# Router logits of a two-layer encoder: router columns stationary, four contraction chunks in column groups, a fold matmul per tile

**Trace summary.** One profiled execution on the slowest core, in us unless ns is written; L12 is line 12 of the kernel. 1 busy time (PEld: TensorE's weight loads), 2 busy tenths in 40 slices (PEclk: granted clock), 3 DMA queues, 4 the chain that ended last, 5 costly groups with the idle time before them and its releaser, 6 DMA issues.

```text
span 1134.4 us, 13348 instructions
## 1 busy us (share of the span) xinstructions
PE 1044.8 (92%) x5134; PEld 457.3 (40%) x5134; DVE 259.8 (23%) x567; ACT 149.6 (13%) x262; POOL 11.4 (1%) x26
## 2 busy tenths in 40 slices
PE   6999989999999999999998789999999999999995
PEld 5998763333333333332232453333333333222331
DVE  2565853111111111111101641111111111111114
ACT  4645521000100010001001011001000100000001
POOL 1000000000000000000000000000000000000000
PEclk8999989999999999999999979999999999999998
DMA  9846594999999999999999998999999999999994
GB/s 289 274 148 233 214 387 157 373 422 421 422 421 421 422 423 422 421 422 422 421 421 418 415 380 338 410 422 422 421 422 422 421 422 422 422 422 422 422 421 180
DMA packets 74545, 430.57 MB, mean 380 GB/s; under 512 B 7997, under 2 KB 21613, under 8 KB 25362
## 3 DMA queue, kind: packets, MB, share of 16 engines
q1 hardware_dynamic: 72818, 424.32, 91.9%
q0 software_dynamic: 1696, 5.85, 1.5%
HBM read 429.08 MB, written 1.06 MB: 379 GB/s over the span
## 4 chain that ended last, share of the span: by engine, by line
PE 64%; DMA 25%; DVE 7%; issue 2%; ACT 1%; SPq 1%; DVEq 0%; POOL 0%; POOLq 0%
PE bank L831 42%; DMA ring<-w_up_dram 24%; PE bank L538 4%; PE bank L813 4%; PE bank L863 4%; PE bank L557 2%; PE bank L558 2%; PE bank L559 2%; DVE xT L1451 1%; PE bank L876 1%; DVE slot_r L1142 1%; SPq L432 1%; DMA ring<-w_in_dram 1%; DVE small L1331 1%; PE bank L552 1%
## 5 line engine op out<-in xcount | busy, mean ns | idle before, releaser
L831 PE MATMUL bank<-ring,arena 128*64 128x512 f32 x2048 | 454.9, 595 | 19.1 <-DMA ring<-w_up_dram 17.0
L831 PEld LDWEIGHTS bank<-ring,arena 128*64 128x64 f32 x2048 | 141.7, 137 | 327.3 <-issue 280.0
L831 PE MATMUL bank<-ring,xT 128*64 128x512 f32 x1024 | 226.8, 595 | 0.0
L1445 DVE TENSOR_TENSOR xT<-xT,bank 128x512 f32<-128x512 f32 x32 | 22.0, 688 | 503.2 <-PE bank L831 503.2
L831 PEld LDWEIGHTS bank<-ring,xT 128*64 128x64 f32 x1024 | 70.9, 137 | 133.1 <-issue 125.6
L863 PE MATMUL bank<-xT,arena 64*128 64x512 f32 x256 | 63.6, 615 | 28.7 <-DVE xT L1451 28.7
L939 ACT ACTIVATE arena<-bank 128x512 f32<-128x512 f32 (+2 forms) x67 | 32.9, 491 | 323.7 <-PE bank L813 287.3
L1103 ACT ACTIVATE xT<-bank 128x512 f32<-128x512 f32 x32 | 19.1, 597 | 395.2 <-PE bank L831 395.1
L1451 DVE COPY xT<-bank 128x512 f32<-128x512 f32 x32 | 22.1, 691 | 213.0 <-PE bank L831 213.0
L813 PE MATMUL bank<-x_sb,arena 128*64 128x512 f32 x272 | 64.2, 593 | 0.9 <-DVE arena L1398 0.9
L863 PEld LDWEIGHTS bank<-xT,arena 64*128 64x128 f32 x256 | 22.0, 186 | 72.0 <-DVE xT L1451 56.9
(11 more groups left out here) (187 smaller groups left out, 639.6 us busy)
## 6 DMA issues: line engine op xcount, KB each, us to landing
ring<-w_gate_dram SPq DMA_DIRECT2D x128, 1024.0 KB, 25.8
ring<-w_up_dram SPq DMA_DIRECT2D x128, 1024.0 KB, 25.9
ring<-w_down_dram SPq DMA_DIRECT2D x128, 1024.0 KB, 26.2
ring<-w_in_dram SPq DMA_DIRECT2D x12, 1024.0 KB, 10.7
ring<-w_out_mix_dram SPq DMA_DIRECT2D x4, 1024.0 KB, 4.8
ln_par<-ln_g_dram POOLq DMA_DIRECT2D x4, 512.0 KB, 6.6
ln_par<-ln_b_dram POOLq DMA_DIRECT2D x4, 512.0 KB, 7.3
x_sb<-x_dram SPq DMA_DIRECT2D x2, 512.0 KB, 4.0
```

The lines of the kernel that those rows point to most:

```text
L831: last = mm(dst[SLOTS * h:SLOTS * (h + 1), :], lhs[:, k % 4, SLOTS * (k // 4):SLOTS * (k // 4 + 1)], ring[:, slot, D * kk + HALF * h:D * k ...
L1445: v.tensor_tensor(hidden, silu_g, bank[5][:, :], ALU.mult).then_inc(h_ready, 1)
```

**Old kernel.**

| what | value |
|---|---|
| median of three runs | 1137.98 us |
| the profiled execution, own time | 1136.22 us |
| its span | 1134.4 us |
| PE busy | 1044.8 us (92%) |
| PEld busy | 457.3 us (40%) |
| DVE busy | 259.8 us (23%) |
| ACT busy | 149.6 us (13%) |
| HBM traffic over the span | 379 GB/s |
| chain that ended last: PE, DMA, DVE, ACT | 64%, 25%, 7%, 1% |
| of it the router matmuls, L876 | 1% |

**Reference program.**

```python
def grouped_moe(x, w_router, router_bias, w_gate, w_up, w_down):
    aff = jax.nn.sigmoid((xt @ w_router).astype(jnp.float32))     # xt: 256 x 1024, w_router: 1024 x 16
    sel = aff + router_bias
    ...                                                           # best group of 4, top 2 experts in it
    for e in range(N_EXPERTS):
        h = jax.nn.silu(xt @ w_gate[e]) * (xt @ w_up[e])
        y = y + gates[:, e:e + 1] * (h @ w_down[e])
```

**Patch.** The router's matrix is laid out on the host as 128 x 8 x 32, with zeros in the upper 16 columns of each chunk. For each tile a chunk of 32 router columns is stationary and the 128 tokens of `xT` are moving; chunk k goes to column group k % 4, that is to rows 32 (k % 4) to 32 (k % 4) + 31 of bank 5. So chunks k and k + 4 accumulate in the same rows. ScalarE copies the 128 x 128 partial sums to `parts` in SBUF, and one matmul a tile with the constant `fold` (1 where row mod 32 is the column) adds the four groups and brings tokens back onto partitions. The fold of tile 0 comes after the transposes of tile 1.

```diff
+def router_columns(w):
+    a = np.zeros((P, KD, 2 * NE), np.float32)
+    a[:, :, 0:NE] = np.asarray(w).reshape(KD, P, NE).transpose(1, 0, 2)
+    return a
...
+    c[:, C_FOLD:C_FOLD + NE] = s % (2 * NE) == np.arange(NE)[None, :]
...
-        router_w = cut(KD * NE).rearrange("p (k e) -> p k e", k=KD)
+        router_w = cut(KD * 2 * NE).rearrange("p (k e) -> p k e", k=KD)
...
+        parts = arena[:, 1280:1536].rearrange("p (t n) -> p t n", t=NT)
...
-            pool.dma_start(router_w, A["w_router"].rearrange("(k p) e -> p k e", p=P)).then_inc(tables_in, 16)
+            pool.dma_start(router_w, A["router_columns"]).then_inc(tables_in, 16)
...
             def route_and_run(layer, first_turn):
                 pe.wait_ge(tables_in, 64)
-                for t in range(NT):
-                    transpose_tile(t, (x_ready, 2 * NT * layer + t + 1))
-
-                    pe.wait_ge(T_act, (6, 7)[t] + 5 * layer)
-                    if t:
-                        pe.wait_ge(T_dve, 5 + 3 * layer)
+
+                def partial_logits(t):
+
                     for k in range(KD):
-                        last = mm(bank[4][:, NE * t:NE * (t + 1)], xT[:, k, P * t:P * (t + 1)], router_w[:, k, :],
-                                  start=k == 0, stop=k == KD - 1)
-                last.then_inc(logits_psum, 1)
+                        rows = slice(2 * NE * (k % 4), 2 * NE * (k % 4 + 1))
+                        last = mm(bank[5][rows, P * t:P * (t + 1)], router_w[:, k, :], xT[:, k, P * t:P * (t + 1)],
+                                  start=k < 4, stop=k >= 4)
+                    last.then_inc(parts_psum, 1)
+
+                def fold_logits(t):
+
+                    pe.wait_ge(parts_ready, NT * layer + t + 1)
+                    return mm(bank[4][:, NE * t:NE * (t + 1)], parts[:, t, :], fold, start=True, stop=True)
+
+                transpose_tile(0, (x_ready, 2 * NT * layer + 1))
+                pe.wait_ge(T_act, 6 + 5 * layer)
+                partial_logits(0)
+                transpose_tile(1, (x_ready, 2 * NT * layer + 2))
+                fold_logits(0)
+                pe.wait_ge(T_act, 7 + 5 * layer)
+                pe.wait_ge(T_dve, 5 + 3 * layer)
+                partial_logits(1)
+                fold_logits(1).then_inc(logits_psum, 1)
                 seed_residual(stop=True)
...
+            def copy_parts(i):
+                act.wait_ge(parts_psum, i + 1)
+                copy(parts[:, i % NT, :], bank[5][:, P * (i % NT):P * (i % NT + 1)]).then_inc(parts_ready, 1)
...
                 deviations(2 * layer, (1,))
+                copy_parts(NT * layer)
                 copy_transposed(1 + layer, (2,))
+                copy_parts(NT * layer + 1)
                 act.wait_ge(logits_psum, layer + 1)
                 fn(affinity.rearrange("p t e -> p (t e)"), bank[4][:, 0:2 * NE], ACT.Sigmoid).then_inc(aff_ready, 1)
```

More of the change, by code:

```diff
@@ L52 @@
 TURNS = NE // BODY
-SMALL = 640
+SMALL = 784
 NONE = 1000.0
@@ L145, in reached @@
     return max(P * s - POOL_REACH, 0), min(P * (s + 1) + POOL_REACH, TOKENS)
-C_IDENT, C_ALPHA, C_RANK, C_ONES, C_IOTA, C_EARLIER, C_WIDTH = 0, 128, 256, 384, 512, 640, 656
+C_IDENT, C_ALPHA, C_RANK, C_ONES, C_IOTA, C_EARLIER, C_FOLD, C_WIDTH = 0, 128, 256, 384, 512, 640, 656, 672
 M_CUM, M_REST, M_FLIP, M_WIDTH = 0, 512, 768, 896
@@ L224, in build @@
         ones = consts[:, C_ONES:C_ONES + P]
+        fold = consts[:, C_FOLD:C_FOLD + NE]
         iota_slots = consts[:, C_IOTA:C_IOTA + SLOTS]
@@ L353, in build @@
         var_ready, ln_sd, x_ready = sem("var_ready"), sem("ln_sd"), sem("x_ready")
+        parts_psum, parts_ready = sem("parts_psum"), sem("parts_ready")
         logits_psum, aff_ready, routed_ready, rank_psum, count_psum, rounds_ready = (sem(n) for n in ("logits_psum", "aff_ready", "routed_ready", "rank_psum", "count_psum", "rounds_ready"))
@@ L1486 @@
     arrays = {name: np.ascontiguousarray(inputs[name]) for name in NAMES}
+    arrays["router_columns"] = router_columns(arrays.pop("w_router"))
     arrays.update(constants())
```

**Effect.** Change in run time: -0.21%.

The changed kernel takes 1137.12 us (median of 20 runs, 1133.62 to 1139.57), the kernel before 1139.47 us in its 20 runs of the same comparison (1136.64 to 1142.84). The ratio is 0.9979, with a 95% interval of 0.9970 to 0.9988. That is 2.4 us less, between 1.4 and 3.4 us. The profiled execution took 1134.43 us, with a span of 1132.6 us, against 1136.22 and 1134.4 us.

What follows compares the result with a forecast made beforehand. The router was taken as bound on TensorE by loading 128 stationary columns, 0.225 us a pass at half clock. Gains of 2.0 us a layer, 4.0 in sum, less 1 us for the clock, gave 1135.0 us, range 1131.5 to 1139.0.

Steps and rivals of the forecast that it cites:

- 1.2 us a tile instead of 3.60: Router, both layers: if four column groups run side by side, a tile's sixteen passes take about 0.9 us plus fill.
- The rival case of the forecast: Router: groups don't overlap, a tile still takes 3.6 us, additions cost 1.6 us a layer: 1141 us; no chance of its own.
- its terms of 0.3, 0.4 and 0.8 us: Added on tile 1: ScalarE copy about 0.3 us, fold about 0.4, sigmoid's table load outlasting the fold by some 0.8.
- tile 0 gains 1.1 us, not 2.4: Router, tile 0: transposes of tile 1 wait for VectorE until 163.31 us, so they start 1.1 us earlier, not 2.4.
- The step that failed: Sigmoid's 1.28 us table load: exposed by some 0.8 us in layer 0, hidden in layer 1 by residual seeds ending after routing.
- a forecast of 2.0 in layer 0: Layer 0, router to first expert: tile 0's 1.1 us earlier start plus 0.9 us left of tile 1 wins 2.0 us.
- 2.0 in layer 1: Layer 1: TensorE gains about 1.7 us for tile 1 and 0.7 for tile 0, less what routing binds: 2.0 us.
- The earlier first expert: Both layers: the expert weight ring is full before the first expert, the stream restarts earlier, and the 4.0 us gain stays.
- The deduction for the clock: Whole kernel: 1 us taken off for gaps in TensorE's work, after which the clock may return later.

**Why the prediction was right, and where a step of it was not.**

The forecast was 1135.0 us from 1137.98, 3 us less, in a range of 1131.5 to 1139.0. Measured were a ratio of 0.9979 (0.9970 to 0.9988), 2.4 us less, and 1137.12 us. Of the 2.1 us between 1135.0 and 1137.12, 1.5 us is that the kernel before stood at 1139.47 us in this comparison and not at 1137.98. The size of the gain came out near because errors offset each other, as told below.

**The main cause: the router's sixteen passes a tile, three times shorter at the same clock because four column groups run side by side.** The forecast was 1.2 us a tile instead of 3.60. Measured: 1.08 us at half clock and 0.64 us at full. With the same narrow weight loads but all chunks in one column group a tile took 3.48 us at half clock and 1.91 at full, no less to speak of than the old form's 3.60 and 1.93, and the kernel was 0.42% slower than before (0.26 to 0.59%); in its trace that loss lay outside the router, in experts and mixer at a lower clock, so it is no price of the passes. With the passes tripled, 128 passes more cost 28.0 us in the old form, 0.219 us each, and 5.8 us in the new, 0.045 us each (about 3.9 us by the six of its ten runs that lie together near 1139.4 us). The rival case of the forecast, groups that do not overlap and 1141 us, did not come; its terms of 0.3, 0.4 and 0.8 us add to 1.5 us a layer and not 1.6. The Trainium skill, TensorEngine Tiling (Array Packing), section Theoretical Speedup, gives up to 4x where the small dimension is 32 or less, here the 32 stationary columns. By that the trace agrees in kind, with 3.48 over 1.08, 3.2x, at half clock and 1.91 over 0.64, 3.0x, at full.

**More than half of the saved pass time was not won.** The forecast said that tile 0 gains 1.1 us, not 2.4, because the transposes of tile 1 then wait for VectorE. In the chains, counted from the first LayerNorm row in layer 0, they start after 8.97 us instead of 10.20, 1.23 us earlier. Tile 1 saves 2.5 us on TensorE and pays 0.3 us for the copy, 0.6 us for the fold, where 0.4 was forecast, and 0.7 us until the table load is done. At the sigmoid 1.91 us is left of the 5.0 us saved on the two tiles.

**The step that failed: in which layer the table load is on the path.** The forecast had the sigmoid's table load of 1.28 us exposed by 0.8 us in layer 0, and hidden behind the residual seeds (the matmuls that start the accumulators) in layer 1. Its size was near: the sigmoid started when the load ended, 0.66 us after the fold in layer 0 and 0.65 us in layer 1. What ended last was the other way round. In layer 0 the sigmoid came 1.91 us earlier after the LayerNorm, but the seeds took 6.08 us against 5.06 before, because about 4.7 us of them ran at half clock, and VectorE waited 0.21 us for the matmuls behind them that rank the tokens; the first expert gained 1.74 us. Without the load's 0.66 us the ranking would have waited for the same seeds, so in that layer the load cost nothing (an estimate from these times). In layer 1 the seeds had held VectorE up by 0.70 us in the kernel before. In the changed one the clock came back at about 665.3 us, the seeds ended at 667.42, and routing, ready at 667.59, released the ranking with the table load in its chain, where it cost about 0.65 us. The sigmoid's 2.02 us and the 0.70 us of waiting that fell away make the 2.69 us there. The sums came near all the same, partly by luck: 1.74 us for a forecast of 2.0 in layer 0, 2.69 for 2.0 in layer 1, and the excess in layer 1 goes with a clock that came back earlier in this execution. The Trainium skill, ScalarE activation tables: per-element evaluation and per-set limits, section What a function is on this engine, puts two functions in different sets one load of 1283 ns apart; the trace agrees, 1.28 us.

**The earlier first expert keeps its gain, though one premise was wrong.** The forecast was that the ring of weights is full in both layers before the first expert, so that an earlier expert restarts the stream earlier. In layer 0 it was: the DMA share was 0.00 in the 5.7 us before the first expert. In layer 1 it was not: the share was 1.01, at 416 GB/s, right up to the first expert of the kernel before, and 1.00, at 411 GB/s, in the changed one. The gain was kept there too. From the first expert to the last streams of layer 0 it is 437.64 us before and 437.55 us after, and from the first expert of layer 1 to the end 458.88 and 458.75 us. So nothing of the gain is lost behind the router to waits for weights.

**The deduction for the clock was right in sign and too small.** The forecast took 1 us off. In the profiled execution 2.0 us went in the pooling mixer, whose code is untouched: its 32 passes took 5.97 us, with the clock at half until about 641.4 us, against 3.97 us at full clock. Over the two router stretches and the mixer, 1.74 + 2.69 - 2.0 makes 2.4 us. That this is also the measured difference of the medians is luck as far as anything shows, as the two executions themselves differ by 1.8 us. That the clock takes as much in a typical run is not shown: the mean granted clock is the same with and without the change, 0.980 over the 20 changed runs and between 0.978 and 0.980 in three later sets of runs of the kernel before.

**In every trace with the clock at full the gain is gone.** With dummy matmuls in TensorE's gaps the clock stayed at full, and LayerNorm to first expert took 23.75 and 25.16 us in the old form, 24.08 and 25.15 us in the new. Two more executions, with larger dummy matmuls, agree: 27.51 and 29.99 us in the old form, 27.62 and 30.10 in the new. The times of the two kernels with the smaller dummy matmuls (0.9967 and 0.9958 of the kernel before, each within about 0.0017) are too close to tell. Where their runs had the same mean clock of 0.993 to 0.995, the old form took 1129.88 to 1130.65 us in three runs and the new one 1131.25 to 1132.42 us in six. At full clock the old sixteen passes take 1.93 us with the table load hidden behind them; the new ones take 0.64, but the copy (0.28) and the load (1.28) now come one after the other, and from the start of the last copy of transposes to the sigmoid it is 3.13 us against 2.80.

**What was ruled out.** The table's contiguous layout alone, with the old matmuls, did not make the kernel faster: 1.0016 of the kernel before (1.0002 to 1.0030). The first LayerNorm row of layer 0 started at 155.18 us on average in the six profiles with the padded table and at 154.53 us in the four with the old one; that may be a cost of 0.65 us at the start, but it rests on single executions. That the table load could be taken off the path by an early activation of the same set was not tried.

**What to carry to other kernels.**

This product with few output columns was bound by loading 128 stationary columns; with the narrow operand stationary the column groups were what paid, and narrow loads in one group paid almost nothing (3.48 us against 3.60). Before counting passes as a gain, look at which engine releases the next step, and at what the shorter stretch used to hide: here the wait for VectorE took back half of the first tile's 2.5 us, and a ScalarE copy, the fold and a table load 1.6 us of the second tile's. Price a short TensorE stretch at the clock granted there, and ask what it is worth at full clock, since filling gaps may be worth more: the kernel before with dummy matmuls in its gaps was 0.33% faster, the change 0.21%, both together 0.42%, with intervals of about 0.17% around the first and the last.

**What the runs showed of the hardware.**

- The run-to-run spread goes with TensorE's clock. Over 28 runs of the kernel before, the mean granted clock lay between 0.974 and 0.984, and the time fell by 0.64 us for each 0.001 of it, with a correlation of -0.83. Compare the clock of stretches before explaining a difference of 2 us between two executions.
- The clock fell to half while TensorE was working again, after idle times as short as those around the LayerNorm: 2.04 us ahead of the transposes of tile 0 in layer 0, with the clock down from about 159.7 us on in the kernel before. Such a gap does not always bring it: with all chunks in one column group the clock stayed at 1.00 from the LayerNorm to the first expert of layer 1, after the same 1.30 us of idle time ahead of the transposes after which it fell in the kernel before. With matmuls in those gaps it stayed at full in both router stretches of the two profiled executions, at which the spans were 1128.8 and 1130.2 us.
- The half clock does not always stay near the gap. With all chunks in one column group it was back at full at 165.3 us, and fell again in the first expert, between 181.56 and 187 us, a stretch in which TensorE was busy all the time:

```profile
165.30:181.56 16.26, 11.24 (x59) 6.71 (x59) 8.22 (x49) 3.21 (x6) 0.34 (x1) 1.00 0.36 150
181.56:187.00 5.44, 5.44 (x18) 1.80 (x20) 0.96 (x4) 0.00 (x0) 0.00 (x0) 0.69 0.23 60
```

The two rows are busy time by window of that kernel. The first has TensorE busy 11.24 of 16.26 us at a clock of 1.00, the second 5.44 of 5.44 us at 0.69. Before the fall came the sparser stretch.
